# Delta net: the output norm shared out anew among ScalarE, VectorE and GpSimd, and the first half's output copy moved to VectorE

### What is the reference?

```python
def step(state, inp):
    qg_i, kg_i, u_i, w_i, qk_i, gl_i = inp
    v_new = u_i - einsum('bhck,bhkv->bhcv', w_i, state)
    o_i = einsum('bhck,bhkv->bhcv', qg_i, state) + einsum('bhij,bhjv->bhiv', qk_i, v_new)
    state = state * gl_i[..., None, None] + einsum('bhck,bhcv->bhkv', kg_i, v_new)
    return state, o_i
...
    o = (o_fwd + o_bwd).transpose(0, 2, 1, 3)
    o = o * lax.rsqrt(mean(o * o, axis=-1, keepdims=True) + EPS) * g_out
    o = o * silu(gate.reshape(b, s, DN_HEADS, DN_HEAD_V))
```

### What was edited?

In the first half the copy of bank 6 to `dn_oT` moves from ScalarE's step 14 to VectorE's step 15. In the second half ScalarE squares bank 6 directly into `oq` in step 14, VectorE multiplies bank 6 by the gate and then sums the squares in step 15, and GpSimd scales to `oy` in step 17; the copy `of` and GpSimd's square and gating are gone. VectorE's order in a beat with steps 3, 7, 11 and 15 becomes 3, 7, 15, 11, and GpSimd does step 17 first in its beat. VectorE's step 3 reads the PSUM bank `bz` and no longer `Mb`. GpSimd's step 5 is one instruction in place of two.

```diff
@@ -264,7 +264,7 @@
         Rb = [A.alloc("Rb%d" % i, [128, 4, 128], BF16) for i in range(2)]
         Yv = [A.alloc("Yv%d" % i, [128, 4, 128], BF16) for i in range(2)]
         Vn = [A.alloc("Vn%d" % i, [128, 4, 128], BF16) for i in range(2)]
-        of = A.alloc("of0", [128, 512], F32)
+        A.alloc("of0", [128, 512], F32)
         og = A.view("gbc", [128, 512], F32)
         oq = A.view("gbc", [128, 512], F32, at=2048)
         oy = [A.alloc("oy%d" % i, [128, 4, 128], BF16) for i in range(2)]
@@ -337,7 +337,7 @@
             sem("e_" + k) for k in ("dp", "dx", "gm", "ep", "ex", "d2", "qk", "m", "kq", "kg", "gi"))
         l_z, l_y, l_v, l_c = sem("l_z"), sem("l_y"), sem("l_v"), sem("l_c")
         s_z, s_p1, s_y, s_p2, s_v, s_p3, s_s, s_po, s_o = (sem("s_" + k) for k in ("z", "p1", "y", "p2", "v", "p3", "s", "po", "o"))
-        o_sq, o_ms, o_ln, o_rs, o_g, o_y, o_t, o_e = (sem("o_" + k) for k in ("sq", "ms", "ln", "rs", "g", "y", "t", "e"))
+        o_sq, o_ms, o_ln, o_rs, o_y, o_t, o_e = (sem("o_" + k) for k in ("sq", "ms", "ln", "rs", "y", "t", "e"))
         ep_mm, ep_sq, ep_rs, ep_rc, ep_st, ep_ad = (sem("ep_" + k) for k in ("mm", "sq", "rs", "rc", "st", "ad"))
         m_o, m_a1, m_s1, m_x1, m_n1, m_h1 = (sem("m_" + k) for k in ("o", "a1", "s1", "x1", "n1", "h1"))
         m_t2, m_tp, m_t3 = ([sem("m_%s%d" % (k, i)) for i in range(2)] for k in ("t2", "tp", "t3"))
@@ -982,9 +982,9 @@
             d_, s_ = n % 2, n // 2
             return d_, s_, (s_ if d_ == 0 else 15 - s_)
 
-        def beats(e, work):
+        def beats(e, work, turn=lambda r: r):
             for g in range(4 * NU + 16):
-                for n in reversed(range(max(0, (g - 19 + 3) // 4), min(NU - 1, g // 4) + 1)):
+                for n in sorted(range(max(0, (g - 19 + 3) // 4), min(NU - 1, g // 4) + 1), key=lambda n: turn(g - 4 * n)):
                     work(e, n, g - 4 * n)
 
 
@@ -1129,7 +1129,6 @@
             act.sem_inc(ph["act"], 1)
             begin(act, "dn")
             act_dn(act)
-            act.wait_ge(o_g, 16)
             act_mid(act)
             for tg in range(2):
                 for i in range(NFI if tg == 0 else 0, NFF):
@@ -1282,14 +1281,12 @@
                     act.wait_ge(s_po, n - 1)
                 act.copy(out=Sb[d_][(s_ + 1) % 2].rearrange("p h i -> p (h i)"), in_=bank(7)).then_inc(s_s, 1)
             elif r == 14:
-                act.wait_ge(s_po, n + 1)
-                if s_ < 8:
-                    act.copy(out=dn_oT[:, :, TS[t]], in_=heads(bank(6))).then_inc(s_o, 1)
-                else:
+                if s_ >= 8:
+                    act.wait_ge(s_po, n + 1)
                     m = n - 16
                     if m:
-                        act.wait_ge(o_g, m)
-                    act.copy(out=of, in_=bank(6)).then_inc(s_o, 1)
+                        act.wait_ge(o_ms, m)
+                    act.activation(out=oq, in_=bank(6), func=AF.Square).then_inc(o_sq, 1)
             elif r == 16 and s_ >= 8:
                 m = n - 16
                 act.wait_ge(o_ms, m + 1)
@@ -1490,8 +1487,8 @@
                     dve_product(dve, h, bank(2 * FILL[h][1] + 1))
 
         def dve_dn(dve):
-            beats(dve, dve_unit)
-            dve.wait_ge(o_y, 16)
+            beats(dve, dve_unit, lambda r: 8 if r == 15 else r)
+            dve.wait_ge(o_ms, 16)
             dve.sem_inc(ph["dve"], 1)
 
         def dve_unit(dve, n, r):
@@ -1509,12 +1506,12 @@
                     dve.wait_ge(l_y, upto(LY, n - 2, 3))
                 dve.tensor_tensor(out=Mb[n % 2], in0=gm[:, :, 0, :], in1=heads(D2[n % 2]), op=ALU.mult).then_inc(e_m, 1)
             elif r == 3:
-                dve.wait_ge(e_m, n + 1)
+                dve.wait_ge(l_z, upto(LZ, n, 3))
                 if n >= 2:
                     dve.wait_ge(l_y, upto(LY, n - 2, 4))
                 else:
                     dve.wait_ge(s_z, 4)
-                dve.tensor_tensor(out=joined(Vb[:, 7 * d_, :, :], d_, 0), in0=joined(Mb[n % 2], d_, 0), in1=bc(joined(lmask(d_, 0), d_, 0).unsqueeze(1), [128, 4, 64, 1]), op=ALU.mult).then_inc(l_v, 1)
+                dve.tensor_tensor(out=joined(Vb[:, 7 * d_, :, :], d_, 0), in0=joined(heads(bz(n)), d_, 0), in1=bc(joined(lmask(d_, 0), d_, 0).unsqueeze(1), [128, 4, 64, 1]), op=ALU.mult).then_inc(l_v, 1)
             elif 4 <= r <= 9:
                 k = r - 3
                 dve.wait_ge(l_z, upto(LZ, n, r))
@@ -1529,19 +1526,17 @@
                 if n >= 2:
                     dve.wait_ge(s_p2, n - 1)
                 dve.tensor_tensor(out=Yv[n % 2], in0=vtok[:, t, :, :], in1=heads(bank(7)), op=ALU.subtract).then_inc(s_y, 1)
-            elif r == 15 and s_ >= 8:
+            elif r == 15 and s_ < 8:
+                dve.wait_ge(s_po, n + 1)
+                dve.tensor_copy(out=dn_oT[:, :, TS[t]], in_=heads(bank(6))).then_inc(s_o, 1)
+            elif r == 15:
                 m = n - 16
                 dve.wait_ge(o_sq, m + 1)
-                if m >= 4:
-                    dve.wait_ge(o_y, m - 3)
+                if m:
+                    dve.wait_ge(o_y, m)
+                dve.tensor_tensor(out=og, in0=bank(6), in1=gate_s[:, t, :], op=ALU.mult).then_inc(s_o, 1)
                 dve.tensor_reduce(out=small[:, 4 * (m % 4):4 * (m % 4) + 4], in_=heads(oq), axis=AX.X, op=ALU.add).then_inc(o_ms, 1)
-            elif r == 17 and s_ >= 8:
-                m = n - 16
-                dve.wait_ge(o_rs, m + 1)
-                dve.wait_ge(o_g, m + 1)
-                if m >= 2:
-                    dve.wait_ge(o_t, m - 1)
-                dve.tensor_tensor(out=oy[m % 2], in0=heads(og), in1=bc(small[:, 4 * (m % 4):4 * (m % 4) + 4].unsqueeze(2), [128, 4, 128]), op=ALU.mult).then_inc(o_y, 1)
+
 
 
         def gpsimd_program(pool):
@@ -1598,8 +1593,8 @@
             begin(pool, "dn")
             for q in range(2):
                 pool.dma_start(out=wo_at[q * 64:(q + 1) * 64], in_=w_out[q * 256:(q + 1) * 256, :].rearrange("(j d) n -> d j n", d=64)).then_inc(d_wo, 16)
-            beats(pool, pool_unit)
-            pool.wait_ge(o_g, 16)
+            beats(pool, pool_unit, lambda r: 0 if r == 17 else r)
+            pool.wait_ge(o_y, 16)
             pool.sem_inc(ph["pool"], 1)
             wdv = w_dn.rearrange("(c p) n -> p c n", p=128)
             for g in range(MB):
@@ -1665,9 +1660,7 @@
                 pool.wait_ge(e_ex, n + 1)
                 if n >= 3:
                     pool.wait_ge(s_po, n - 2)
-                for a_ in range(2):
-                    ins = pool.tensor_tensor(out=kqg[n % 3][:, :, a_, :], in0=kqT[:, :, t, a_, :], in1=heads(eg[n % 2]), op=ALU.mult)
-                ins.then_inc(e_kq, 1)
+                pool.tensor_tensor(out=kqg[n % 3], in0=kqT[:, :, t, :, :], in1=bc(heads(eg[n % 2]).unsqueeze(2), [128, 4, 2, 128]), op=ALU.mult).then_inc(e_kq, 1)
             elif n == NU - 1 and r == 6:
 
                 pool.wait_ge(e_gm, NU)
@@ -1679,15 +1672,14 @@
                     pool.wait_ge(s_p3, n - 1)
                 pool.tensor_tensor(out=kgb[n % 2], in0=ktok[:, t, :, :], in1=bc(kgs[:, 4 * d_:4 * d_ + 4, t:t + 1], [128, 4, 128]), op=ALU.mult).then_inc(e_kg, 1)
                 pool.tensor_tensor(out=gib[n % 2], in0=bc(identb.unsqueeze(1), [128, 4, 128]), in1=bc(gl[:, 4 * d_:4 * d_ + 4, t:t + 1], [128, 4, 128]), op=ALU.mult).then_inc(e_gi, 1)
-            elif r == 15 and s_ >= 8:
+            elif r == 17 and s_ >= 8:
                 m = n - 16
+                pool.wait_ge(o_rs, m + 1)
                 pool.wait_ge(s_o, n + 1)
-                if m:
-                    pool.wait_ge(o_ms, m)
-                pool.tensor_tensor(out=oq, in0=of, in1=of, op=ALU.mult).then_inc(o_sq, 1)
-                if m:
-                    pool.wait_ge(o_y, m)
-                pool.tensor_tensor(out=og, in0=of, in1=gate_s[:, t, :], op=ALU.mult).then_inc(o_g, 1)
+                if m >= 2:
+                    pool.wait_ge(o_t, m - 1)
+                pool.tensor_tensor(out=oy[m % 2], in0=heads(og), in1=bc(small[:, 4 * (m % 4):4 * (m % 4) + 4].unsqueeze(2), [128, 4, 128]), op=ALU.mult).then_inc(o_y, 1)
+
 
 
         def sync_program(sp):
```

### What does the profiler show before the change?

The page is one execution under the profiler, slowest core; times in us unless marked ns, Lnnn a source line. Parts: engine busy times, 40 slices in busy tenths (PEclk is TensorE's granted clock), DMA queues, the critical chain, the costliest instruction groups (busy, mean ns, idle before and its releaser), DMA issues.

```text
span 1255.2 us, 23954 instructions; the slowest of 8 cores (1245.5 to 1255.2 us)
## 1 busy us (share of the span) xinstructions
PE 1147.7 (91%) x7959; PEld 618.1 (49%) x7959; DVE 634.8 (51%) x1041; ACT 615.6 (49%) x1267; POOL 485.9 (39%) x416
## 2 busy tenths in 40 slices
PE   2688899999799998886789999999999999999997
PEld 1344445454477776764334444434444444444443
DVE  4676565567488888883557997522121111212111
ACT  3465436666389998884557777741111111111111
POOL 0332325442488889995324554221101220000022
PEclk9899999999799999997899999999999999999999
DMA  7987162431200000007945967777742124442011
GB/s 175 171 153 137 22 116 49 83 69 50 51 3 3 2 3 2 3 2 135 231 78 116 172 111 103 118 133 119 120 84 63 51 67 80 72 84 52 17 51 68
DMA packets 103570, 101.00 MB, mean 80 GB/s; under 512 B 72312, under 2 KB 83844, under 8 KB 103452
## 3 DMA queue, kind: packets, MB, share of 16 engines
q0 software_dynamic: 22896, 45.13, 22.9%
q1 hardware_dynamic: 80556, 54.34, 18.5%
HBM read 112.91 MB, written 8.59 MB: 97 GB/s over the span
## 4 chain that ended last, share of the span: by engine, by line
PE 72%; DMA 7%; POOL 6%; ACT 5%; issue 5%; DVE 4%; SPq 0%; ACTq 0%; DVEq 0%; POOLq 0%
PE pb L732 21%; PE pb L750 11%; PE pb L891 7%; DMA arena<-arena 6%; PE pb L765 4%; PE pb L781 4%; PE pb L799 3%; PE pb L840 3%; PE pb L1054 2%; PE pb L952 2%; PE pb L967 2%; POOL arena L1669 2%; PE pb L1058 2%; DMA arena<-x 1%; POOL arena L1681 1%
## 5 line engine op out<-in xcount | busy, mean ns | idle before, releaser
L732 PE MATMUL pb<-arena 128*128 128x512 bf16 x1216 | 262.8, 379 | 2.4 <-DVE arena L1415 2.4
L732 PEld LDWEIGHTS pb<-arena 128*128 128x128 bf16 x1216 | 118.9, 98 | 146.2 <-issue 2.9
L1415 DVE TENSOR_TENSOR arena<-pb,arena 128x512 bf16<-128x512 f32 x88 | 57.2, 687 | 219.5 <-ACT arena L1157 219.3
L1157 ACT ACTIVATE arena<-pb 128x512 bf16<-128x512 f32 x88 | 48.3, 594 | 218.1 <-PE pb L732 216.7
L750 PE MATMUL pb<-arena 128*128 128x512 bf16 x660 | 142.8, 379 | 0.0
L1272 ACT CAST arena<-pb 128x512 bf16<-128x512 f32 x224 | 124.6, 603 | 17.5 <-PE pb L1058 13.1
L1655 POOL DMA_DIRECT2D arena<-w_gu x40 | 21.5, 537 | 255.3 <-PE pb L732 196.6
L1054 PE MATMUL pb<-arena 128*128 128x128 bf16 x896 | 87.9, 221 | 22.6 <-DVE arena L1521 17.7
L750 PEld LDWEIGHTS pb<-arena 128*128 128x128 bf16 x660 | 64.6, 98 | 77.9
L687 POOL TENSOR_TENSOR arena<-arena 128x1024 f32<-128x1024 f32 (+1 forms) x16 | 36.4, 2275 | 150.7 <-DVE arena L654 144.2
L1521 DVE TENSOR_TENSOR arena<-pb,arena 128x256 bf16<-128x256 f32 x192 | 78.7, 420 | 26.0 <-PE pb L1054 23.8
(11 more groups left out here) (224 smaller groups left out, 2265.4 us busy)
## 6 DMA issues: line engine op xcount, KB each, us to landing
arena<-w_gu POOLq DMA_DIRECT2D x44, 512.0 KB, 6.2
arena<-x SPq DMA_DIRECT2D x32, 512.0 KB, 6.2
out<-arena SPq DMA_DIRECT2D x15, 512.0 KB, 2.6
arena<-arena SPq DMA_DIRECT2D x24, 256.4 KB, 3.8
arena<-w_dn POOLq DMA_DIRECT2D x11, 512.0 KB, 8.4
arena<-w_inr POOLq DMA_DIRECT2D x4, 1024.0 KB, 14.4
arena<-w_ckv POOLq DMA_DIRECT2D x4, 1024.0 KB, 11.4
arena<-w_cqt POOLq DMA_DIRECT2D x1, 2048.0 KB, 30.3
```

What stands on the lines that cost most here:

```text
L732: ins = pe.matmul(out=bank(B + 2 * a_ + nn), lhsT=w_[:, c, a_, :], rhs=h3T[:, c, CS[tg * 2 + nn]], start=c == 0, stop=c == 7)
L1415: dve.tensor_tensor(out=aT[(h // 2) % NFF][:, CS[h % 2]], in0=src, in1=sg[h % 2], op=ALU.mult).then_inc(f_at, 1)
```

### What were the times without the change?

| what | value |
| --- | --- |
| median of 3 runs | 1254.28 us (1253.43 to 1256.15) |
| the profiled execution: its time, its span on the slowest core | 1256.71 us, 1255.2 us |
| delta net stage, slowest core | about 330 to 600 us of the span |
| L1687 POOL square `oq`, x16 | 16.6 us, mean 1036 ns |
| L1690 POOL gating `og`, x16 | 18.4 us, mean 1150 ns |
| L1544 DVE scaling `oy`, x16 | 19.7 us, mean 1229 ns |
| L1505 DVE product from PSUM, 128x512, in the same window | mean 681 ns |
| L1517 DVE first masked copy, min/median/max | 437/519/1170 ns |
| L1521 DVE masked copy from PSUM, 128x256 | mean 420 ns |

### What happened to the run time?

Run time went up by 1.6%.

The kernel after the change takes 1275.20 us, median of 4 runs (1272.37 to 1277.06), against 1254.45 us before (median of 4 as well); the ratio is 1.0161 with a 95% interval of 1.0146 to 1.0176, so it is slower by about 20 us. The profiled execution took 1275.41 us with a span of 1273.9 us on its slowest core. In some executions of every kernel the cores of one die show a lower granted clock and the time is longer, so times, ratios and rows here are those of the undisturbed executions and dies alone.

The account below looks back on a forecast made before the run. The prediction took TensorE (38.4 us of 40) to bound the first half and GpSimd (39.65 of 40) the second. A 14 us loss in the first less 3 us gained in the second gave +11 us: 1265 us, range 1249 to 1276.

Parts of the forecast that it names:

- The first half has no slack: First half: TensorE, busy 38.4 us of 40, has nothing to pay a stall with, so 14 us are lost.
- The stall: TensorE's wait for bank 6 at each new unit, both halves: 0.8 to 1.0 us a unit.
- ScalarE's old drain: ScalarE's emptying of bank 6 before the change, done at 424.17; VectorE's read was to free it at 425.37.
- GpSimd is relieved: Second half: square and gating leave GpSimd, scaling comes; its work falls from 8.1 to some 7.1 us a unit.
- the second half's sum: Second half: TensorE's 7.1 us, 0.9 us of stall and 0.2 us of gaps make 8.2 us a unit, perhaps 3 us left.
- the old gaps: Second half: TensorE's idle time from before the change, of which some 0.2 us a unit was to remain.
- TensorE's term: Second half: TensorE's own work, put at 7.1 us of the 8.2 us a unit.
- way to the other side: Masked copies run early: stall 0.3 us, second half 7.5 us a unit, +5 - 13, near 1246 us; chance of faster 0.22.

### Why was the prediction right in direction and short by half?

The prediction said 1265 us, 11 us slower; 1275.2 us was measured, some 20 us slower.

The main cause is the place of VectorE's read of PSUM bank 6. TensorE writes the next unit's exponents there, and has nothing else to do ahead of it. The changed kernel lets VectorE empty the bank behind two masked copies of the same beat, and TensorE stands idle for 0.83 us at each new unit of the first half. Moving that copy alone to VectorE in the kernel before raised it from 1257.1 to 1272.1 us (ratio 1.0122, 1.0084 to 1.0160). Putting VectorE's read first in the beat, with every instruction of the change on its new engine and the sum of squares moved behind step 11, gave 1256.9 us, ratio 0.9999 (0.9984 to 1.0014) to the kernel before: the first half then took 6.82 us a unit and the second 8.24, against 6.70 and 8.27 before and 7.69 and 8.65 after the change.

Point by point:

- The first half has no slack. The prediction said that TensorE is busy 38.4 of 40 us there and that any stall is paid in full. This held: the period, from one unit's first instruction on TensorE to the next one's, went from 6.70 to 7.69 us on every core.
- The stall, predicted at 0.8 to 1.0 us a unit, 14 us in all. TensorE's idle time was 0.83 us a unit and the period grew by 0.99 us, over 16 units 15.8 us. The predicted time from ScalarE's old drain to VectorE's new one was right almost to the digit (from TensorE's product of step 3, line 1044, to its next step 0, line 1028, 425.4 - 423.33 = 2.07 us by the forecast and 2.11 us measured). The Trainium skill says in "PSUM — Partial Sum Buffer", section "Engine vs sequencer instructions", that the lists of ScalarE, VectorE and GpSimd are strict FIFOs and that matmuls start in program order. The trace agrees: the output product that the copy of bank 6 reads had started its last matmul at 420.64, and the copy still started only at 421.97, behind the masked copies that started at 421.25 and 421.63; TensorE's later matmuls all stood behind line 1028.
- GpSimd is relieved. Its load was to fall from 8.1 to 7.1 us a unit. It was 39.65 / 40 x 8.27 = 8.2 us before and fell further, to 28.29 / 40 x 8.65 = 6.1 us.
- The failed step is the second half's sum: "TensorE's 7.1 us, the 0.9 us stall and some 0.2 us of the old gaps make 8.2 us", 3 us left over. The second half took 8.65 us, 0.37 us a unit more than before, some 4 us lost over 11 units. TensorE's term was small already in its own rows, 34.97 / 40 x 8.31 = 7.3 us, with which the sum is 8.4 us and nothing is left over (and from 8.31 to 8.2 us over 16 units would have been 1.8 us, not 3); after the change TensorE was busy 33.37 / 40 x 8.65 = 7.2 us. The stall on bank 6 was smaller than said, 0.41 us. The gaps were mis-sized most. Before, TensorE was idle 1.04 us a unit, in one wait for a masked copy of VectorE, which stood behind a sum of squares that waited for GpSimd's square. That wait went, but TensorE now waited 0.59 us for ScalarE's copy of step 5, 0.26 us for its copy of the transposed output, and stood idle 0.21 us ahead of the output product, together 1.06 us in place of 0.2.
- So GpSimd's relief was worth nothing. It freed the engine that was full, and the period went to a loop through TensorE, VectorE's read of bank 6 and ScalarE's list. Without ScalarE's logarithm (0.32 us with its gap) this period fell from 8.65 to 8.30 us, and with bank 6 read first it fell to 8.24 us: both are on the loop. The rows before gave a hint and no more: the square that ScalarE gets takes the place of a copy, so in the second half the change took nothing off ScalarE, which was busy 34.41 / 40 x 8.27 = 7.1 us a unit. A full GpSimd did not mean that the period was its work either: with VectorE's step 3 read from PSUM and GpSimd's step 5 as one instruction, and nothing else changed, GpSimd was busy 36.45 us of 40 in place of 39.65, and the second half took 8.35 us a unit.
- The tail was left out. The stage's end became 4.7 us shorter (why was not tried; GpSimd's two steps of a unit have become one there), but VectorE's first step of the next stage then waited 14.59 us for a load, and the next stage's output projections took 3.3 us longer from first to last. Taken from the last unit's first matmul, that step came 43.3 us later before and 44.6 us later after. The trace names the load as what ended the wait; no run moved it.
- The prediction's way to the other side, a stall of only 0.3 us with a second half at 7.5 us, did not come about. The stall was 0.41 us there and the period 8.65 us; even with the read moved first, the second half took 8.24 us, no better than the 8.27 us of before.

The other parts of the change do not explain the loss. Step 3's read from PSUM and GpSimd's merged step 5, put into the kernel before, gave 1.0011 (0.9992 to 1.0030), and step 3 back on SBUF in the changed kernel left both periods as they were. With the first half's output copy back on ScalarE and the rest of the change kept, what remains is the second half's 0.37 to 0.40 us a unit: that kernel took 1261.5 us, ratio 1.0031 (0.9997 to 1.0065), with 5.2 us more from the first to the last unit than before. Which of the second half's moves makes up how much of that was not separated; the kernel that reads bank 6 first no longer has it.

### What carries over to other kernels?

When a buffer's reader moves to another engine, work out when that engine's list reaches it, and what the engine that wants the buffer next can do meanwhile; VectorE's idle share of 18% in the first half (32.77 us busy of 40) said nothing about that. A beat order is a priority list, so the instruction that frees something for another engine belongs first. And before the full engine is relieved, sum the waits of the one that would be next (here TensorE), with every copy it needs from its neighbours: here the other three were busy 34 to 35 us of 40, and in this change GpSimd's fall from 8.2 to 6.1 us of work a unit was worth nothing.

### What did the runs show of the hardware?

Step 3's masked copy (128x256) took 437 to 1170 ns from SBUF in the kernel before, and 437 to 456 ns from PSUM after:

```profile
L1514 DVE TENSOR_TENSOR arena<-pb,arena x32: 437/450/456, 333.7 to 578.9; 128x256 bf16<-128x256 f32 x32
```

The Trainium skill, "SBUF — State Buffer", section "SBUF: two separate sides", says that a VectorE operation with two SBUF inputs and a GpSimd operation that reads SBUF exclude each other on a shared pair of ports for a whole instruction. The traces fit it, though no run looks at the ports themselves: in the changed kernel with step 3 back on SBUF the copy ran up to 907 ns. GpSimd's product over 128x1024 as one instruction took 2.14 us, against two of 1.16 us:

```profile
L1663 POOL TENSOR_TENSOR arena<-arena x32: 2136/2142/2149, 337.5 to 584.5; 128x1024 bf16<-128x1024 bf16 x32
```

GpSimd's scaling from float32 to bfloat16 took 1.04 us, where VectorE took 1.23 us on average for the same work in the kernel before. That average hides two cases, as the trace of the kernel before shows:

```profile
560.54 1.22 DVE L1544 TENSOR_TENSOR arena<-arena 128x512 bf16<-128x512 f32 x1
...
586.39 0.69 DVE L1544 TENSOR_TENSOR arena<-arena 128x512 bf16<-128x512 f32 x1 [1.61 <-ACT arena L1299]
```

While GpSimd was busy, it took 1.18 to 1.58 us; in the stage's last two units, where GpSimd stood idle at that moment, it took 0.69 us. This scaling, too, has two inputs in SBUF.
